# A ring of nine weight pieces, a loop over three experts, and token rows stored in chunks, in a mixture-of-experts stage

## The chip, the core and the metric

The kernel runs on one core of one Trainium2 chip. The metric is the device time of one execution in microseconds (us). The kernel before took 2166.86 us (median of 3 runs, 2165.31 to 2169.81).

## The reference, cut to what matters

The program is a two-layer block (gated linear attention, latent attention, four feed-forward parts), then a second block with a recurrence and a Fourier part, and at its end a layer with 16 experts. The change touches this last layer alone:

```python
def expert_choice_moe(h, w_router, w_gate, w_up, w_down):
    cap = CAPACITY_FACTOR * s // N_EXPERTS            # 2 * 256 // 16 = 32 tokens for each expert
    aff = jax.nn.softmax(h @ w_router, axis=-1)       # 256 tokens x 16 experts
    gate, idx = lax.top_k(transpose(aff), cap)        # each expert chooses its 32 tokens
    xin = h[bidx, idx]
    g = jnp.einsum('becd,edf->becf', xin, w_gate)     # w_gate, w_up: 16 x 1024 x 2048
    u = jnp.einsum('becd,edf->becf', xin, w_up)
    eo = jnp.einsum('becf,efd->becd', jax.nn.silu(g) * u, w_down)   # w_down: 16 x 2048 x 1024
    return zeros.at[bidx, idx].add(gate * eo)
...
x = x + expert_choice_moe(rmsnorm(x), ...);  return rmsnorm(x)
```

The weights are float32: 8.4 MB for each of the three matrices of each expert, 403 MB in all.

## The kernel before

**Pieces and ring.** Each matrix of an expert is loaded in four pieces of 2 MB, so an expert has twelve: pieces 0 to 3 are gate, 4 to 7 up, 8 to 11 down. They are numbered through all experts, n = 0 to 191. Piece n lands in buffer `wide(n % 10)`: nine of the ten buffers lie in the tensor `bulk`, the fifth (index 4) in `keep`. SyncE (SP) issues all loads. From the eleventh on it waits until TensorE (PE) has used the piece that was in the buffer (`moe_used`, L826 to L832), so ten loads are in flight or landed at any time. The first ten loads go out while the part before is still running, each when its buffer's earlier content is dead.

**An expert on PE** (`expert`, L1477 to L1530). Pieces 0 to 7 multiply the 32 gathered tokens (L1495; four column groups of the array side by side). VectorE (DVE) multiplies the two results (L2587), PE transposes the product (L1500) and the gate matrix (L1505), gathers the tokens of the next expert (L1473), and then uses pieces 8 to 11 (L1518). Four more matmuls (L1528) add the expert's rows, scaled and scattered, onto the accumulator `ybank`.

**The gather** (L1467 to L1475) is sixteen matmuls of 32 columns with a one-hot matrix `S1`: for each of eight groups of 128 features and each half of the tokens it loads a 128x128 block of the token rows `xn` as weights. A feature's place is c * 8 + k, so the block of group k is every eighth element of a row. Each float32 matmul is two instructions in the trace, each with its own LDWEIGHTS. The result is copied by DVE to `xe` (L2572), which the next expert's pieces 0 to 7 need.

**Before the first gather.** PE transposes the rows of x back (L1429), ScalarE (ACT) copies them scaled from PSUM to `xn` in four pieces of 128x512 (`xr0` to `xr3`, L1956; the trace gives these copies as L1658, the line of a helper), DVE finds the top 32 scores of each expert (L2551, L2552), and writes the slot of every token for every expert to `slot_rows` (L2565). DVE builds the one-hot matrix of an expert from a column of it (L2578).

**Code.** On PE the first expert stands alone, then a loop of two rounds over five experts, then five experts written out; five times twelve pieces is a whole number of turns of ten buffers. On SP there is a loop of three rounds over 60 loads. On DVE the last expert stands apart: it has no next one to build the one-hot for, to gather or to copy tokens for. ACT and GpSimd (POOL) loop over all experts.

**The end.** After the last expert ACT squares the accumulated rows (L1976) and takes the root (L1982), DVE scales them (L2619), and SP stores four outputs (L835).

Of the kernel before, what the change touches and what calls it, by code (L numbers as in the profile page):

```python
# [28 lines left out]
P = 128  # L29
D = 1024  # L30
KD = D // P
T = 256
TT = T // P
FF = 2816
EPS = 1e-6
HALF = 512
# [22 lines left out]

NE, CAP, FE = 16, 32, 2048  # L60
WIDES = 10
WARM = 8
NJ = P // CAP

# [72 lines left out]
def program(nc, A, out):  # L137
    ctx = ExitStack()
    with ctx:
# [72 lines left out]
        def bank(b):  # L212
            return ps[:, b, :]
# [5 lines left out]

        def slot(s):  # L220
            return wall[:, s * SLOT:(s + 1) * SLOT]

        def wide(b):
            w = (1, 2, 8, 7, None, 4, 6, 3, 0, 5)[b]
            if w is None:
                return keep[:, 2 * KD * T:4 * KD * T]
            return bulk[:, 2 * w * SLOT:2 * (w + 1) * SLOT]
# [136 lines left out]
        def tbank(name):  # L364
            return bank(where[name][1])
# [237 lines left out]
        def v3(off, a, b):  # L603
            return view(off, a * b).rearrange("p (a b) -> p a b", a=a)
# [59 lines left out]
        eout = flat(xT)[:, 0:2 * HALF].rearrange("p (h n) -> p h n", h=2)  # L664
        E0 = 8 * SLOT
        aff = v3(E0, TT, NE)
        slot_rows = v3(E0 + 32, TT, NE)
        S1 = v3(E0 + 72, TT, CAP)
        sge = v3(E0 + 136, TT, P)
        pe_T = v3(E0 + 392, TT, P)  # L670
# [33 lines left out]
        def _(sp):  # L704
# [85 lines left out]
            def expert_load(e, i, n):  # L790

                w = A[("w_gate_2", "w_up_2", "w_down_2")[i // 4]]
                w = w[bass.ds(e, 1)].rearrange("a k n -> (a k) n") if not isinstance(e, int) else w[e]
                if i < 8:
                    src = w.rearrange("(p k) n -> p (k n)", p=P)[:, (i % 4) * 2 * SLOT:(i % 4 + 1) * 2 * SLOT]
                else:
                    src = w.rearrange("(j p b) n -> j p (b n)", j=NJ, p=P)[i - 8]
                sp.dma_start(wide(n % WIDES), src).then_inc(moe_ready[n % WIDES], 16)

            sp.dma_start(ident, A["const"][:, C_ID:C_ID + P]).then_inc(ident_loaded, 16)  # L800
            for t in range(TT):
# [15 lines left out]
            for i in range(12):  # L817
# [8 lines left out]
                if i >= WIDES:  # L826
                    sp.wait_ge(moe_used, i - WIDES + 1)
                expert_load(0, i, i)
            with sp.Fori(0, 3) as q:
                for m in range(60):  # L830
                    sp.wait_ge(moe_used, 60 * q + 12 + m - WIDES + 1)
                    expert_load(5 * q + 1 + m // 12, m % 12, 12 + m)  # L832
            for n, (t, h) in enumerate((t, h) for t in range(TT) for h in range(2)):
                sp.wait_ge(out_done, n + 1)
                sp.dma_start(out[0][t * P:(t + 1) * P, h * HALF:(h + 1) * HALF],  # L835
# [77 lines left out]
        def _(pe):  # L913
# [553 lines left out]
            def gather(e):  # L1467

                pe.wait_ge(onehot_ready, e + 1)
                for k in range(KD):  # L1470
                    for t in range(TT):
                        of_k = xn[:, t, :].rearrange("p (c k) -> p k c", k=KD)[:, k, :]
                        ins = pe.matmul(bank(1)[:, T + k * CAP:T + (k + 1) * CAP], of_k, S1[:, t, :],  # L1473
                                        start=(k == t == 0), stop=(t == TT - 1), skip_group_check=True)
                ins.then_inc(gx_done, 1)  # L1475

            def expert(e, n0, q, last=False):  # L1477

                def landed_wide(i):
                    n = n0 + i  # L1480
                    pe.wait_ge(moe_ready[n % WIDES], 16 * (n // WIDES + 1) + (96 * q if q is not None else 0))
                    return wide(n % WIDES)

                pe.wait_ge(xe_ready, e + 1)
                for i in range(8):
                    half = i // 4
                    if i == 0 and q is not None:
                        pe.wait_ge(hT_ready, e)
                    if i == 4 and q is not None:
                        pe.wait_ge(peT_ready, e)  # L1490
                    w = landed_wide(i).rearrange("p (k n) -> p k n", k=2)
                    for kk in range(2):
                        k = 2 * (i % 4) + kk
                        for j in range(NJ):
                            ins = pe.matmul(ps[j * CAP:(j + 1) * CAP, half, :], xe[:, k, :],  # L1495
                                            w[:, kk, j * HALF:(j + 1) * HALF], start=(k == 0), stop=(k == KD - 1))
                    ins.then_inc(moe_used, 1)
                pe.wait_ge(eh_done, e + 1)
                for b in range(4):
                    ins = pe.transpose(bank(0)[:, b * P:(b + 1) * P],  # L1500
                                       ehid.rearrange("p (q b) -> p b q", b=4)[:, b, :], ident)
                ins.then_inc(tr_done, 1)
                pe.wait_ge(sge_ready, e + 1)
                for t in range(TT):
                    ins = pe.transpose(bank(1)[:, t * P:(t + 1) * P], sge[:, t, :], ident)  # L1505
                ins.then_inc(tr_done, 1)
                if not last:
                    gather(e + 1)
                pe.wait_ge(hT_ready, e + 1)
                if q is not None:  # L1510
                    pe.wait_ge(eo_act, e)
                    pe.wait_ge(eo_dve, e)
                for i in range(8, 12):
                    j = i - 8
                    w = landed_wide(i).rearrange("p (c n) -> p c n", c=4)
                    for h in range(2):
                        for c in range(4):
                            ins = pe.matmul(ps[c * CAP:(c + 1) * CAP, 2 + h, :],  # L1518
                                            ehT[:, c * P + j * CAP:c * P + (j + 1) * CAP],
                                            w[:, c, h * HALF:(h + 1) * HALF], start=(j == 0), stop=(j == NJ - 1))  # L1520
                        if i == 11 and h == 0:
                            ins.then_inc(dn_half, 1)
                    ins.then_inc(moe_used, 1)
                pe.wait_ge(peT_ready, e + 1)
                for h in range(2):
                    pe.wait_ge((eo_act, eo_dve)[h], e + 1)
                    for t in range(TT):
                        ins = pe.matmul(ybank[:, t, h, :], pe_T[:, t, :], eout[:, h, :], start=False, stop=False,  # L1528
                                        skip_group_check=True)
                        ins.then_inc(y_done if h == 0 or t == 0 else cmb_done, 1)  # L1530

            gather(0)
            expert(0, 0, None)
            with pe.Fori(0, 2) as q:
                for r in range(5):
                    expert(5 * q + 1 + r, 12 + 12 * r, q)
            for r in range(5):
                expert(11 + r, 12 + 12 * r, 2, last=(r == 4))


        @block.scalar
        def _(act):
# [109 lines left out]
            def evac(name, dst, src=None, func=ACT.Copy, **kw):  # L1652

                if where[name][2] != "act":
                    return
                act.wait_ge(tile_done, done(name))
                src = tbank(name)[:, 0:T] if src is None else src
                act.activation(dst, src, func, **kw).then_inc(act_out, 1)  # L1658
# [294 lines left out]
                                     bias=small[:, 40 + t:41 + t], accum_out=small[:, 42 + t:43 + t])  # L1953
            ins.then_inc(r_exp, 1)
            for i in range(4):
                evac(f"xr{i}", xn[:, i // 2, (i % 2) * HALF:(i % 2 + 1) * HALF], tbank(f"xr{i}"),  # L1956
                     scale=rcol[:, i // 2:i // 2 + 1])


# [26 lines left out]
        def _(dve):  # L1986
# [563 lines left out]
            for r in range(CAP // 8):  # L2550
# [7 lines left out]
                else:  # L2558
# [3 lines left out]
            dve.tensor_scalar(flat(mask), tbank("slt")[:, 0:TT * NE], -1.0, None, ALU.is_equal).then_inc(dve_out, 1)  # L2562
            dve.wait_ge(*out_of("slt"))
            dve.wait_ge(tile_done, done("cum"))
            dve.scalar_tensor_tensor(out=slot_rows, in0=tbank("cum")[:, 0:TT * NE].rearrange("p (t e) -> p t e", t=TT),  # L2565
                                     scalar=1.0, in1=mask, op0=ALU.add, op1=ALU.mult).then_inc(dve_out, 1)

            def tokens(e):
# [9 lines left out]
                dve.tensor_tensor(S1, slot_rows[:, :, bass.ds(e, 1)].broadcast_to([P, TT, CAP]),  # L2578
                                  iota.unsqueeze(1).broadcast_to([P, TT, CAP]), ALU.is_equal).then_inc(onehot_ready, 1)

            def expert(e, first=False, last=False):
                dve.wait_ge(sge_ready, e + 1)
                if not last:
                    onehot(e + 1)
                dve.wait_ge(moe_used, 12 * e + 8)
                dve.wait_ge(es_done, e + 1)
                dve.tensor_tensor(ehid, esilu, bank(1), ALU.mult).then_inc(eh_done, 1)  # L2587
                if last:
                    dve.wait_ge(tr_done, 2 * NE)
                else:  # L2590
                    dve.wait_ge(gx_done, e + 2)
                if not first:
                    dve.wait_ge(cmb_done, e)
                dve.tensor_copy(flat(pe_T), bank(1)[:, 0:TT * P]).then_inc(peT_ready, 1)
                if not last:
                    tokens(e + 1)
                dve.wait_ge(moe_used, 12 * e + 12)
                dve.tensor_copy(eout[:, 1, :], bank(3)).then_inc(eo_dve, 1)

# [2 lines left out]
            dve.wait_ge(gain2_loaded, 16)  # L2602
            tokens(0)
            expert(0, first=True)
            with dve.Fori(1, NE - 1) as e:
                expert(e)
            expert(NE - 1, last=True)
            for t in range(TT):
                dve.wait_ge(ssq_done, t + 1)
                dve.tensor_scalar(small[:, 16 + t:17 + t], small[:, 16 + t:17 + t], 1.0 / D, EPS, ALU.mult,  # L2610
# [150 lines left out]
```

## Time and profile before

| | |
|---|---|
| time of the three runs | 2165.31, 2166.86, 2169.81 us |
| profiled execution | 2165.59 us, its span 2163.8 us |
| PE busy | 1867.6 us (86%) |
| PE weight loads | 1406.6 us (65%) |
| DVE, ACT, POOL busy | 817.1, 601.0, 128.0 us |
| DMA | 604.32 MB, mean 279 GB/s |
| the chain that ended last | PE 61%, DMA 32%, DVE 4%, ACT 2% |

The span runs from the first instruction to the last; 1.8 us of the profiled execution's time lie outside. The share of busy time is an average over stages of different kind: the layer with the experts begins at about 1238 us, and the page's line of GB/s in 40 slices (54 us each) shows that the memory traffic there is more than twice that of the stages before. The page's "PEclk" is the granted TensorE clock: 9 is full speed (2.4 GHz), and in a short window 0.50 is half of it (1.2 GHz).

### The profile page before, as it was taken

What the parts mean: (1) busy time and instruction counts of PE and PEld (TensorE: products, weight loads), DVE (VectorE), ACT (ScalarE), POOL (GpSimd) and SP (SyncE); (2) the same over time, 40 slices, a digit from 0 to 9 for tenths busy, and PEclk for the clock granted to TensorE, in tenths of its full rate; (3) what the DMA queues carried; (4) which work ended last, traced back from release to release, by engine and by line L of the source; (5) the groups of instructions that cost most, each with busy time, mean ns of one, the idle gap of its engine ahead of it and who ended that gap; (6) DMA issues with size and microseconds to landing.
All of it is one profiled execution on the core that took longest, in us unless ns stands there. A gap on an engine that the chain in (4) does not pass through costs nothing.

```text
span 2163.8 us, 30690 instructions
## 1 busy us (share of the span) xinstructions
PE 1867.6 (86%) x13246; PEld 1406.6 (65%) x13246; DVE 817.1 (38%) x959; ACT 601.0 (28%) x698; POOL 128.0 (6%) x106
## 2 busy tenths in 40 slices
PE   7999998999999999899999997777677677777775
PEld 7999996999999997599999932222222222222221
DVE  6556557755756564766558500000000000000000
ACT  5334546433543354553337300000000000000001
POOL 3100001400000010120002000000000000000000
PEclk9999999999999999999999988778777777877878
DMA  6555451555545554055565899999999999999997
GB/s 232 195 187 171 159 179 38 189 192 184 195 156 192 197 170 131 20 173 169 196 196 175 368 386 427 428 427 428 427 427 428 428 428 427 428 428 428 428 428 305
DMA packets 181648, 604.32 MB, mean 279 GB/s; under 512 B 11936, under 2 KB 139424, under 8 KB 156976
## 3 DMA queue, kind: packets, MB, share of 16 engines
q1 hardware_dynamic: 179216, 600.40, 71.6%
q10 hardware_dynamic: 2080, 1.96, 0.3%
q8 instruction: 79, 1.29, 0.2%
q0 software_dynamic: 256, 0.52, 0.1%
q14 instruction: 17, 0.14, 0.0%
HBM read 601.81 MB, written 1.05 MB: 279 GB/s over the span
## 4 chain that ended last, share of the span: by engine, by line
PE 61%; DMA 32%; DVE 4%; ACT 2%; issue 1%; SPq 0%; DVEq 0%; ACTq 0%
DMA bulk<-in_w_up 24%; PE ps L984 19%; PE ps L996 11%; PE ps L1473 5%; DMA bulk<-in_w_gate 4%; PE ps L1518 3%; PE ps L1148 3%; PE ps L1495 3%; DMA bulk<-in_w_down 2%; PE ps L954 2%; PE ps L1050 1%; PE ps L1051 1%; PE ps L1049 1%; PE ps L1059 1%; PE ps L1061 1%; PE ps L1060 1%
## 5 line engine op out<-in xcount | busy, mean ns | idle before, releaser
L1495 PE MATMUL ps<-bulk,keep 128*32 128x512 f32 x1840 | 296.9, 779 | 206.5 <-DMA bulk<-in_w_up 111.6
L984 PE MATMUL ps<-part,part 128*128 128x256 f32 x3840 | 460.4, 280 | 0.7 <-DVE part L2038 0.7
L984 PEld LDWEIGHTS ps<-part,part 128*128 128x128 f32 x3840 | 456.1, 188 | 1.1 <-DVE part L2038 0.9
L1495 PEld LDWEIGHTS ps<-bulk,keep 128*32 128x32 f32 x1840 | 57.7, 126 | 436.3 <-DMA bulk<-in_w_up 150.2
L2038 DVE TENSOR_TENSOR part<-bulk,part 128x2048 fp32r<-128x2048 f32 x88 | 203.4, 2352 | 253.9 <-ACT part L1582 253.0
L996 PE MATMUL ps<-part,part 128*128 128x256 f32 x2112 | 255.4, 279 | 1.9 <-DVE keep L2140 1.1
L996 PEld LDWEIGHTS ps<-part,part 128*128 128x128 f32 x2112 | 251.6, 188 | 2.3 <-ACT keep L1658 1.3
L2587 DVE TENSOR_TENSOR keep<-keep,ps 128x512 f32<-128x512 f32 x16 | 11.0, 687 | 588.9 <-PE ps L1495 588.9
L1582 ACT ACTIVATE part<-bulk 128x2048 fp32r<-128x2048 f32 x86 | 160.2, 1911 | 255.2 <-DMA bulk<-in_ffn_w_up 255.2
L1518 PE MATMUL ps<-bulk,keep 128*32 128x512 f32 x928 | 134.6, 734 | 13.0 <-DMA bulk<-in_w_down 12.4
L1473 PE MATMUL ps<-bulk,keep 128*128 128x32 f32 x512 | 123.1, 418 | 0.7 <-DVE bulk L2578 0.7
L1473 PEld LDWEIGHTS ps<-bulk,keep 128*128 128x128 f32 x512 | 123.2, 335 | 0.8 <-issue 0.8
L2047 DVE TENSOR_TENSOR part<-bulk,part 128x2048 fp32r<-128x2048 f32 x46 | 105.0, 2299 | 47.5 <-ACT part L1597 47.3
L1597 ACT ACTIVATE part<-bulk 128x2048 fp32r<-128x2048 f32 x49 | 92.7, 1910 | 49.7 <-PE ps L1051 16.7
L2042 DVE TENSOR_TENSOR part<-bulk,part 128x2048 fp32r<-128x2048 f32 x44 | 100.9, 2293 | 4.8 <-ACT part L1587 4.8
L1518 PEld LDWEIGHTS ps<-bulk,keep 128*32 128x32 f32 x928 | 31.6, 131 | 105.6 <-issue 79.8
L1962 ACT ACTIVATE keep<-ps 128x512 f32<-128x512 f32 x16 | 9.6, 597 | 317.7 <-PE ps L1495 317.7
L1964 ACT ACTIVATE keep<-ps 128x512 f32<-128x512 f32 x16 | 9.6, 597 | 314.4 <-PE ps L1500 314.4
L1049 PE MATMUL ps<-part,part 128*128 128x256 f32 x304 | 85.9, 283 | 0.0
L1050 PE MATMUL ps<-part,part 128*128 128x256 f32 x304 | 85.3, 281 | 0.0
L1587 ACT ACTIVATE part<-bulk 128x2048 fp32r<-128x2048 f32 x44 | 83.9, 1906 | 5.2 <-DMA bulk<-in_ffn_w_down 5.2
L1051 PE MATMUL ps<-part,part 128*128 128x256 f32 x304 | 85.0, 279 | 0.0
(284 smaller groups left out, 2060.0 us busy)
## 6 DMA issues: line engine op xcount, KB each, us to landing
bulk<-in_w_gate SPq DMA_DIRECT2D x58, 2048.0 KB, 45.9
bulk<-in_w_down SPq DMA_DIRECT2D x58, 2048.0 KB, 46.2
bulk<-in_w_up SPq DMA_DIRECT2D x57, 2048.0 KB, 41.9
bulk<-in_ffn_w_gate SPq DMA_DIRECT2D x44, 1024.0 KB, 7.3
bulk<-in_ffn_w_up SPq DMA_DIRECT2D x44, 1024.0 KB, 9.8
bulk<-in_ffn_w_down SPq DMA_DIRECT2D x44, 1024.0 KB, 5.0
bulk<-in_w_out SPq DMA_DIRECT2D x16, 1024.0 KB, 4.8
bulk<-in_gla_w_in SPq DMA_DIRECT2D x14, 1024.0 KB, 5.1
```

The costliest lines, as they stand in the source:

```text
L984: ins = pe.matmul(y, w_, x_, start=(k == m == 0), stop=(k == KD - 1 and m == 2))
L996: ins = pe.matmul(yT(d), w_, h_, start=(first and d % 2 == j == m == 0), stop=(last and j == 1 and m == 2), skip_group_check=True)
L1049: pe.matmul(y, w_h, src[0][:, k, :], start=(k == 0), stop=False)
L1050: pe.matmul(y, w_h, src[1][:, k, :], start=False, stop=False)
L1051: ins = pe.matmul(y, w_l, src[0][:, k, :], start=False, stop=(k == KD - 1))
L1473: ins = pe.matmul(bank(1)[:, T + k * CAP:T + (k + 1) * CAP], of_k, S1[:, t, :], start=(k == t == 0), stop=(t == TT - 1), skip_group_check= ...
L1495: ins = pe.matmul(ps[j * CAP:(j + 1) * CAP, half, :], xe[:, k, :], w[:, kk, j * HALF:(j + 1) * HALF], start=(k == 0), stop=(k == KD - 1))
L1518: ins = pe.matmul(ps[c * CAP:(c + 1) * CAP, 2 + h, :], ehT[:, c * P + j * CAP:c * P + (j + 1) * CAP], w[:, c, h * HALF:(h + 1) * HALF], st ...
L1582: act.activation(hi(w_hi(f, b, i)), slot(3 * b + i), ACT.Copy).then_inc(gu_hi, 1)
L2038: dve.tensor_tensor(hi(slot(3 * b + i)), slot(3 * b + i), as32(w_hi(f, b, i)), ALU.subtract).then_inc(gu_split, 1)
L2042: dve.tensor_tensor(hi(slot(3 * b + 2)), slot(3 * b + 2), as32(w_hi(f, b, 2)), ALU.subtract).then_inc(dn_split, 1)
L2047: dve.tensor_tensor(hi(mslot(key)), mslot(key), as32(mix_hi_part(key)), ALU.subtract).then_inc(mix_split, 1)
```

## The change

Three things are changed.

- The ring has ten buffers for pieces 0 to 9 only, and nine from piece 10 on: piece n >= 10 lands in buffer (n - 10) % 9. The tenth buffer is used once. SP waits, from piece 12 on, for the use of the piece nine numbers back. Three experts (36 pieces) are now a whole number of turns, so PE loops five rounds over three experts, and SP five rounds over 36 loads. `load_turn` counts on which turn of its buffer a piece is.
- No expert stands apart at the end. The last one also builds a one-hot matrix, gathers and copies tokens for an expert 16 that doesn't exist; `slot_rows` has a seventeenth, unwritten column for it, and nothing reads the result.
- ACT writes `xn` by chunks: it reads PSUM with a step of eight elements and writes runs of 64, so a feature's place is k * 128 + c, and the gather's weight block is 128 elements in a row.

```diff
+RING = 9
...
+        def wide_of(n):
+            return n if n < WIDES else (n - WIDES) % RING
+        def load_turn(n):
+            return sum(wide_of(a) == wide_of(n) for a in range(n + 1))
...
-        slot_rows = v3(E0 + 32, TT, NE)
+        slot_rows = v3(E0 + 32, TT, NE + 1)
...
-                sp.dma_start(wide(n % WIDES), src).then_inc(moe_ready[n % WIDES], 16)
+                sp.dma_start(wide(wide_of(n)), src).then_inc(moe_ready[wide_of(n)], 16)
...
-            with sp.Fori(0, 3) as q:
-                for m in range(60):
-                    sp.wait_ge(moe_used, 60 * q + 12 + m - WIDES + 1)
-                    expert_load(5 * q + 1 + m // 12, m % 12, 12 + m)
+            with sp.Fori(0, 5) as q:
+                for m in range(36):
+                    sp.wait_ge(moe_used, 36 * q + 12 + m - RING + 1)
+                    expert_load(3 * q + 1 + m // 12, m % 12, 12 + m)
...
-                        of_k = xn[:, t, :].rearrange("p (c k) -> p k c", k=KD)[:, k, :]
-                        ins = pe.matmul(bank(1)[:, T + k * CAP:T + (k + 1) * CAP], of_k, S1[:, t, :],
+                        ins = pe.matmul(bank(1)[:, T + k * CAP:T + (k + 1) * CAP], xn[:, t, k * P:(k + 1) * P], S1[:, t, :],
...
-                    pe.wait_ge(moe_ready[n % WIDES], 16 * (n // WIDES + 1) + (96 * q if q is not None else 0))
-                    return wide(n % WIDES)
+                    pe.wait_ge(moe_ready[wide_of(n)], 16 * load_turn(n) + (36 // RING * 16 * q if q is not None else 0))
+                    return wide(wide_of(n))
...
-                if not last:
-                    gather(e + 1)
+                gather(e + 1)
...
-            with pe.Fori(0, 2) as q:
-                for r in range(5):
-                    expert(5 * q + 1 + r, 12 + 12 * r, q)
-            for r in range(5):
-                expert(11 + r, 12 + 12 * r, 2, last=(r == 4))
+            with pe.Fori(0, 5) as q:
+                for r in range(3):
+                    expert(3 * q + 1 + r, 12 + 12 * r, q)
...
-                evac(f"xr{i}", xn[:, i // 2, (i % 2) * HALF:(i % 2 + 1) * HALF], tbank(f"xr{i}"),
+                by_k = xn[:, i // 2, :].rearrange("t (k c) -> t k c", k=KD)[:, :, (i % 2) * P // 2:(i % 2 + 1) * P // 2]
+                evac(f"xr{i}", by_k, tbank(f"xr{i}").rearrange("t (c k) -> t k c", k=KD),
...
-                if not last:
-                    onehot(e + 1)
+                onehot(e + 1)
...
-                if not last:
-                    tokens(e + 1)
+                tokens(e + 1)
...
-            with dve.Fori(1, NE - 1) as e:
+            with dve.Fori(1, NE) as e:
                 expert(e)
-            expert(NE - 1, last=True)
```

How the instructions now stand is shown at two places. The first is TensorE at the end of the program, the last expert; before, from its pieces 4 to 7 on:

```order
L1495 MATMUL ps<-bulk,keep 32x512 x24
L1500 MATMUL ps<-keep 128x128 x4
L1505 MATMUL ps<-keep,bulk 128x128 x2
L1518 MATMUL ps<-bulk,keep 32x512 x32
L1528 MATMUL ps<-keep,bulk 128x512 x4
L139 UNCONDITIONAL_BRANCH
```

The same place after the change, the last of the three experts of the loop (the line numbers are those of the changed file):

```order
L1502 MATMUL ps<-bulk,keep 32x512 x16
L1507 MATMUL ps<-keep 128x128 x4
L1512 MATMUL ps<-keep,bulk 128x128 x2
L1477 REGISTER_ALU
L1480 MATMUL ps<-bulk,keep 128x32 x16
L1524 MATMUL ps<-bulk,keep 32x512 x16
L1488 REGISTER_ALU
L1524 MATMUL ps<-bulk,keep 32x512 x16
L1534 MATMUL ps<-keep,bulk 128x512 x4
L1540 REGISTER_ALU
L1540 COMPARE_AND_BRANCH
L140 UNCONDITIONAL_BRANCH
```

A gather (sixteen matmuls, 32 instructions in the trace) now stands between the transposes and the pieces 8 to 11 of the last expert too. The second place is SyncE's queue, the loads of pieces 22 to 24, where the two rings part; before:

```order
L798 DMA bulk<-in_w_down 128x4096
L831 REGISTER_ALU
L798 ISA
L798 DMA bulk<-in_w_down 128x4096
L831 REGISTER_ALU
L798 ISA
L798 DMA keep<-in_w_gate 128x4096
```

And after the change:

```order
L806 DMA bulk<-in_w_down 128x4096
L839 REGISTER_ALU
L806 ISA
L806 DMA keep<-in_w_down 128x4096
L839 REGISTER_ALU
L806 ISA
L806 DMA bulk<-in_w_gate 128x4096
```

The buffer in `keep` comes round after nine pieces instead of ten. The order of the loads and the instructions around each are the same.

## Rows read from the trace of the kernel before

**Rows 1.** The page: memory traffic in 40 slices of the span.

```profile
GB/s 232 195 187 171 159 179 38 189 192 184 195 156 192 197 170 131 20 173 169 196 196 175 368 386 427 428 427 428 427 427 428 428 428 427 428 428 428 428 428 305
```

**Rows 2.** Stretches: us, engines busy, granted clock, DMA share, GB/s.

```profile
1240.00:1242.00 2.00, 2.00 (x10) 2.00 (x9) 0.00 (x0) 0.00 (x0) 0.00 (x0) 0.53 1.00 426
...
1246.00:1248.00 2.00, 1.41 (x10) 0.58 (x13) 0.56 (x2) 0.00 (x0) 0.00 (x0) 0.50 0.39 164
1248.00:1250.00 2.00, 2.00 (x12) 0.39 (x8) 0.00 (x0) 0.00 (x0) 0.00 (x0) 0.50 0.00 0
1250.00:1252.00 2.00, 2.00 (x20) 0.50 (x16) 0.00 (x0) 0.00 (x0) 0.00 (x0) 0.91 0.33 74
1252.00:1254.00 2.00, 2.00 (x24) 0.60 (x20) 0.00 (x0) 0.00 (x0) 0.00 (x0) 1.00 0.83 303
...
1254.00:2142.00 888.00, 646.04 (x3680) 246.54 (x3676) 34.94 (x76) 28.06 (x47) 11.33 (x30) 0.78 1.01 428
```

**Rows 3.** The chain that ended last: start us, us, what.

```profile
1234.63 1.79 PE ps L1451 x16
...
1238.53 7.81 PE ps L1473 x32
...
1246.91 15.68 PE ps L1495 x128
...
1264.10 0.22 PE ps L1505 x2
1264.32 7.56 PE ps L1473 x32
...
1366.84 0.43 PE ps L1505 x2
1367.26 7.43 PE ps L1473 x32
```

**Rows 4.** Weight loads in short stretches: mean ns after the bar.

```profile
L1419 PEld LDWEIGHTS ps<-keep 128*128 128x128 f32 x19 | 2.3, 192 | 0.0
...
L1473 PEld LDWEIGHTS ps<-bulk,keep 128*128 128x128 f32 x32 | 7.7, 334 | 0.8 <-issue 0.8
...
L1473 PEld LDWEIGHTS ps<-bulk,keep 128*128 128x128 f32 x32 | 7.7, 335 | 0.0
```

**Rows 5.** Timeline: ScalarE's last copy to the token rows, SyncE's loads.

```profile
1234.66 0.69 ACT L1658 ACTIVATE keep<-ps,keep 128x512 f32<-128x512 f32 x1 [0.21 <-PE ps L1429]
...
1225.14 27.49 SPq L798 DMA_DIRECT2D bulk<-in_w_down  x4
1254.18 2.04 SPq L798 DMA_DIRECT2D bulk<-in_w_gate  x2
```

**Rows 6.** The page's DMA issues, and SyncE's waits (total, times, longest us).

```profile
bulk<-in_w_gate SPq DMA_DIRECT2D x58, 2048.0 KB, 45.9
...
SPq L798 <- PE ps L1495: 439.5, 122, 24.5
SPq L798 <- PE ps L1518: 242.1, 60, 12.9
```

**Rows 7.** Timeline of TensorE, DVE at the end of the last expert.

```profile
2136.14 0.38 PE L1505 MATMUL ps<-keep,bulk 128*128 128x128 f32 x2
...
2140.97 3.45 PE L1518 MATMUL ps<-bulk,keep 128*32 128x512 f32 x16 [2.06 <-DMA bulk<-in_w_down]
...
2145.84 1.92 PE L1518 MATMUL ps<-bulk,keep 128*32 128x512 f32 x16 [1.42 <-DMA bulk<-in_w_down]
...
2150.70 2.94 PE L1518 MATMUL ps<-bulk,keep 128*32 128x512 f32 x16 [2.94 <-DMA bulk<-in_w_down]
...
2153.69 0.69 DVE L2598 COPY keep<-ps 128x512 f32<-128x512 f32 x1 [16.70 <-PE ps L1518]
...
2156.09 0.15 DVE L2610 TENSOR_SCALAR keep<-keep 128x1 f32<-128x1 f32 x1 [1.71 <-ACT keep L1976]
```

More of the change, by code:

```diff
@@ L1471, in gather, with expert @@
                     for t in range(TT):
-                        of_k = xn[:, t, :].rearrange("p (c k) -> p k c", k=KD)[:, k, :]
-                        ins = pe.matmul(bank(1)[:, T + k * CAP:T + (k + 1) * CAP], of_k, S1[:, t, :],
+                        ins = pe.matmul(bank(1)[:, T + k * CAP:T + (k + 1) * CAP], xn[:, t, k * P:(k + 1) * P], S1[:, t, :],
                                         start=(k == t == 0), stop=(t == TT - 1), skip_group_check=True)
                 ins.then_inc(gx_done, 1)
-            def expert(e, n0, q, last=False):
+            def expert(e, n0, q):
                 def landed_wide(i):
                     n = n0 + i
-                    pe.wait_ge(moe_ready[n % WIDES], 16 * (n // WIDES + 1) + (96 * q if q is not None else 0))
-                    return wide(n % WIDES)
+                    pe.wait_ge(moe_ready[wide_of(n)], 16 * load_turn(n) + (36 // RING * 16 * q if q is not None else 0))
+                    return wide(wide_of(n))
                 pe.wait_ge(xe_ready, e + 1)
@@ L2564, in _ @@
             dve.wait_ge(tile_done, done("cum"))
-            dve.scalar_tensor_tensor(out=slot_rows, in0=tbank("cum")[:, 0:TT * NE].rearrange("p (t e) -> p t e", t=TT),
+            dve.scalar_tensor_tensor(out=slot_rows[:, :, 0:NE], in0=tbank("cum")[:, 0:TT * NE].rearrange("p (t e) -> p t e", t=TT),
                                      scalar=1.0, in1=mask, op0=ALU.add, op1=ALU.mult).then_inc(dve_out, 1)
@@ L2579, in onehot, with expert @@
                                   iota.unsqueeze(1).broadcast_to([P, TT, CAP]), ALU.is_equal).then_inc(onehot_ready, 1)
-            def expert(e, first=False, last=False):
+            def expert(e, first=False):
                 dve.wait_ge(sge_ready, e + 1)
-                if not last:
-                    onehot(e + 1)
+                onehot(e + 1)
                 dve.wait_ge(moe_used, 12 * e + 8)
@@ L2587, in expert @@
                 dve.tensor_tensor(ehid, esilu, bank(1), ALU.mult).then_inc(eh_done, 1)
[L2588 to L2591, printed above, removed]
+                dve.wait_ge(gx_done, e + 2)
                 if not first:
```

## The prediction

> **What bounds the kernel now.** I read the page's line of memory traffic first. From slice 25 to slice 39 it stands at 427 to 428 GB/s [rows 1], so the experts' stage is a stream of weights. The view by stretches says it exactly: from 1254 to 2142 us the DMA share is 1.01 at 428 GB/s, while the granted clock averages 0.78 and PE has idle time [rows 2]. A piece of 2048 KB is 2.097 MB, so it takes 2.097 / 428 = 4.90 us of the stream. Nothing done to PE, DVE or ACT inside this stretch shortens it; the time moves only if the stream starts earlier, stops in between, or if what follows its last piece changes.
>
> So I read both ends. At the start the DMA share is 0.39 in 1246:1248, 0 in 1248:1250, 0.33 in 1250:1252 and 0.83 in 1252:1254 [rows 2]: the engines stand idle for 1.22 + 2.00 + 1.34 + 0.34 = 4.9 us. The first ten pieces have landed, and load 10 waits for the first piece to be used. The chain says what that use waits for: the first gather, 32 instructions in 7.81 us from 1238.53, then a short copy, then piece 0 from 1246.91 [rows 3]. Piece 0 takes about 3.4 us, as it runs at the half clock; SP's group of loads 8 to 11 is spread out by this wait and load 12 goes out at 1254.18 [rows 5]. At the other end the last piece is started at 2150.70, and everything from there to the end of the span, 2163.8 - 2150.7 = 13.1 us, follows it without overlap [rows 7].
>
> **The change part by part.**
>
> *Token rows in chunks, the first gather.* This is the one edit on the path that sets the end. A record of the gather (one LDWEIGHTS and its matmul) costs 7.81 / 32 = 0.244 us here, and 7.56 / 32 = 0.236 and 7.43 / 32 = 0.232 later [rows 3]. Its LDWEIGHTS takes 334 to 335 ns whether the stretch is mostly at the full clock or at the half one, while a 128x128 LDWEIGHTS of adjacent elements takes 192 [rows 4]. The strided read is the limit, so the edit takes it away. What replaces it: at the full clock 16 records on adjacent weights take 1.79 us, 0.112 each, and two others 0.22, 0.11 each; at the half clock those same two take 0.43, 0.215 each [rows 3]. The clock falls within 1240:1242, whose mean is 0.53 [rows 2]: 0.06 of 0.50 is 6% of 2 us at full, so it falls at about 1240.12. In 1240.12 - 1238.53 = 1.59 us 14 records fit at 0.112; the other 18 take 18 x 0.215 = 3.87 us. Sum 5.46, against 7.81: 2.35 us less. The bounds are 32 x 0.215 = 6.88 (clock low from the start: 0.93 less) and 32 x 0.112 = 3.58 (4.23 less); below both stands no gain at all, if 128-column loads stay at 0.244. I take 2.4, since the clock's fall comes before the gather has got far and what precedes it is unchanged.
>
> Piece 0 is then used 2.4 us earlier, load 10 goes out 2.4 us earlier, and as the engines were idle for 4.9 us the stream takes up all of it: 2.5 us of idleness remain. Every later landing moves by as much. The gain could at most be the whole 4.9.
>
> The other 15 gathers become shorter too, by 0.6 us (half clock) to 4 us (full). PE waits for pieces there, so they are worth nothing.
>
> *ACT's copies.* They now read PSUM with a step of eight and write runs of 64. Their last ends at 1235.35 [rows 5] and PE needs it at 1238.53, which leaves 3.2 us; before the last two ACT waited for PE as well. Each of the four took 0.69. No row here shows this read, so the bounds are 0.69 (cost 0) and, by the only strided-to-adjacent ratio in the rows, 0.244 / 0.112 = 2.2 times, 1.5 us: four of them are then 3.3 us longer in all, most of it absorbed by ACT's own waits of 1.15 and 0.21 us before the last two. Cost nought, or at most some tenths. I take 0. The Trainium skill (SBUF — State Buffer, Door 1: The DMA port swizzle) says that reads crossing to a new 16-byte line each time pay a penalty, and that PSUM's lines are 8 bytes, so a strided read there is slow. The first half agrees with the LDWEIGHTS at 335 against 192 ns [rows 4]; the second half speaks against this edit, and no run yet shows it for ACT.
>
> *Nine buffers.* Loads 10 and 11 wait as before. Load 12 now waits for four used pieces instead of three, and so on for each. The stream stays fed if load n is issued before load n - 1 is done. Count from the use of piece 0: load 10 starts about 1 us later, load 11 is done at 1 + 2 x 4.9 = 10.8. Load 12 needs the fourth use, three pieces on. Pieces 0 to 7 took 15.68 us [rows 3], 3.4 for the first and 1.75 for each other, so it comes at 5.3; with all at the half clock 3 x 3.4 = 10.2. Both are in time. Load 17 needs piece 8, which comes after the transposes and the gather: about 12 + 1.7 + 6 + 2 = 22 against 1 + 7 x 4.9 = 35. Later, SP's longest wait for a use is 24.5 us, and this is the one before piece 0; in the down pieces it is 12.9 [rows 6], while eight outstanding pieces are 39 us of stream. The median from issue to landing, 45.9 us, should fall by one piece to about 41. Cost 0.
>
> *Loops.* PE has four jumps back instead of one, SP four instead of two. PE's jumps lie behind the combine of an expert, where it then waits for pieces; SP's lie in 39 us of slack. DVE leaves its loop after its last copy at 2154.38 and is next wanted at 2156.09 [rows 7], 1.7 us of cover, and a jump costs less than that or eats into this alone. Cost 0.
>
> *The last expert's gather.* It adds 32 records between L1505, which ends at about 2136.5, and piece 8 (the transposed product is copied by ACT beside it). All times here move together, so I reckon in those of before. The gather takes 3.6 to 6.9 us, say 5.5, so piece 8 starts at 2142.0 instead of 2137.0. Pieces 9 and 10 have then landed (2140.97) or nearly so (2145.84), and piece 11 lands at 2150.70 [rows 7]. With piece 8 at 3.45 (half) and 9 and 10 at 1.92: 2142.0 + 3.45 + 1.92 + 1.92 = 2149.3. PE has caught up 1.4 us before the last landing. Cost 0. If the cover fails (gather 6.9 and all four pieces at 3.45) the last use ends at 2136.5 + 6.9 + 13.8 = 2157.2 instead of 2153.64, 3.6 us later. The 17th column of `slot_rows`, the one-hot and the token copy for it are 0.2 and 0.4 us on DVE while it waits.
>
> *The clock at the end.* The last piece took 2.94 us, between 1.92 at the full and 3.45 at the half clock [rows 7]. How it falls in another execution isn't in my hands; with the four combining matmuls it is worth -2 to +1.5 us. Expected 0, and it goes into the range.
>
> **Sum.** 2165.59 - 2.4 = 2163.2 for an execution like the profiled one, which is 1.3 us under the median of the runs shown. Against that median: 2166.86 - 2.4 = 2164.5 us, 0.11% less. A measurement of this kernel tells 0.2% (4.3 us) from no change, so the likeliest case is one that can't be told from none.
>
> **The rivals.**
>
> *A: the adjacent weights load at one pace at either clock.* Then the gather takes 3.6 to 3.7 us wherever the clock falls, and the gain is 4.2: 2162.7. For it: the strided LDWEIGHTS doesn't care for the clock. Against it: the two records of L1505 that take 0.22 at one level take 0.43 at the other [rows 3], though their matmuls are of 128 columns where the gather's are of 32, so the matmul and not the load may be what doubles. The Trainium skill (TensorE: Matmul & The Clock Gate, LDWEIGHTS) gives the load's time as its columns over 1.2, 107 ns for 128, at no particular level of the clock. By that rule the gather would be 32 x 0.107 = 3.4 us and rival A would hold.
>
> *B: the start gives nothing.* ACT's strided copies take over 2 us each (3 times the present) and end when the shorter gather would begin, or the gather isn't faster: 2166.9. For it: the cover is only 3.2 us. Against it: the loads at 192 ns, and ACT's pace of 512 elements in 0.69 us, slow enough to leave a strided read room.
>
> *C: slower, the last gather is exposed.* Place: between L1505 and piece 8 of the last expert. If a record stays at 0.236, the gather is 7.5 us, and with four pieces at 3.45 the last use ends at 2136.5 + 7.5 + 13.8 = 2157.8, 4.2 us late, and the start gives nothing: 2171.1. The point from which it decides: gather and four pieces together over 2153.64 - 2136.5 = 17.1 us. For it: there was no such work here before. Against it: PE that works without a break gets its clock back, as at 1250 [rows 2], and then needs 7.5 + 3.45 + 3 x 1.92 = 16.7.
>
> **How the numbers follow.** Main case 0.50, A 0.22, B 0.16, C 0.12. Main spreads by the gather's bounds and the clock at the end from 2161.5 to 2167.5; A from 2160.5 to 2165. Within A somewhat under half, and of the main case a third, lies below 2162.5 (-0.2%): 0.10 + 0.17, in all 0.27 with nothing from the others. Above 2171.2 (+0.2%) lies half of C and a little of B and of what the median of few runs does: 0.10. The rest, 0.63, can't be told from no change. Range: 2160.8 to 2169, which leaves out the lowest of A and most of C.
>
> **What would show it.** First gather: 32 records in about 5.5 us, 0.112 each and then 0.215 (3.6 speaks for A, over 7 for B and C), LDWEIGHTS near 192 ns. The idle stretch of the DMA queue after 1246 shorter by what the gather loses, and the last landing earlier by the same. ACT's four copies under 2 us each. DMA share 1.01 from there on, landing in about 41 us. In the last expert a wait for the DMA before its last piece; if there is none, C. I am wrong if the stream shows gaps in the loop, if the piece rate isn't 4.90 us, or if the stretch before 1238 us has moved.

## The result and the profile after

The changed kernel takes 2158.34 us (median of 11 runs, 2157.13 to 2162.15) against 2166.86 us before (median of 11, 2163.48 to 2170.17). The ratio is 0.9963 with a 95% interval of 0.9956 to 0.9971: 8 us or 0.37% faster, clear of noise and below the range that was forecast. The profiled execution took 2158.08 us, its span 2156.3; before it was 2165.59 and 2163.8. So 7.5 us of difference are there to be found between two traces. All executions compared here ran in one state, except one of the twelve of the run with chunks alone, which took 2792.91 us at a granted clock of 0.587 and is left out of its ratio.

The page after, whose line of traffic answers to [rows 1], and the page's line of the queue that fetches instructions:

```profile
GB/s 223 196 195 164 162 188 27 191 198 190 195 157 180 199 173 141 20 160 163 188 198 203 334 391 428 427 429 429 429 428 428 429 429 428 428 429 429 429 428 342
...
q8 instruction: 55, 0.90, 0.2%
```

The stream of weights runs at the same 427 to 429 GB/s. Only the last slice stands apart: 342 instead of 305. The second line is the surprise. On the page of before it reads:

```profile
q8 instruction: 79, 1.29, 0.2%
```

The queue moved 79 packets before and moves 55 now: 24 packets, 0.39 MB, fewer. The forecast doesn't mention this line; it is 0.2% of the traffic.

The stretches after, at both ends of the stream, answer to [rows 2] (columns as there):

```profile
1246.00:1248.00 2.00, 1.41 (x9) 0.40 (x12) 0.56 (x2) 0.00 (x0) 0.00 (x0) 0.50 0.45 188
1248.00:1250.00 2.00, 2.00 (x16) 0.47 (x12) 0.00 (x0) 0.00 (x0) 0.00 (x0) 0.67 0.04 16
1250.00:1252.00 2.00, 2.00 (x24) 0.60 (x20) 0.00 (x0) 0.00 (x0) 0.00 (x0) 1.00 0.74 139
...
2140.00:2142.00 2.00, 2.00 (x12) 0.56 (x16) 0.00 (x0) 0.00 (x0) 0.00 (x0) 0.55 1.04 442
2142.00:2144.00 2.00, 1.46 (x8) 0.00 (x0) 0.00 (x0) 0.00 (x0) 0.00 (x0) 0.60 0.48 205
```

And the end of the stream in the kernel before, which the prediction did not look at:

```profile
2140.00:2142.00 2.00, 1.03 (x8) 0.38 (x12) 0.00 (x0) 0.00 (x0) 0.00 (x0) 0.81 1.03 434
2142.00:2144.00 2.00, 2.00 (x12) 0.22 (x4) 0.00 (x0) 0.00 (x0) 0.00 (x0) 0.50 0.65 279
2144.00:2146.00 2.00, 0.58 (x8) 0.16 (x8) 0.00 (x0) 0.00 (x0) 0.00 (x0) 0.84 0.54 229
2146.00:2148.00 2.00, 1.76 (x16) 0.26 (x8) 0.00 (x0) 0.00 (x0) 0.00 (x0) 1.00 0.44 188
2148.00:2150.00 2.00, 0.00 (x0) 0.00 (x0) 0.00 (x0) 0.00 (x0) 0.00 (x0) 1.00 0.23 98
```

Before, the stream ran its last 8 us at about half its rate: some of the 16 DMA engines had finished at 2142 and others worked until 2150. After, all finish within about 2 us. TensorE starts the last piece 0.47 us after the last packet of the stream in both traces (2150.23 and 2150.70 before, 2144.37 and 2144.84 after), so it is the slowest engine that sets the end.

The chain after (start us, us, what) answers to [rows 3], and its last rows to [rows 7]:

```profile
1239.11 7.02 PE ps L1480 x32
...
1263.47 0.22 PE ps L1512 x2
1263.69 4.12 PE ps L1480 x32
...
1307.59 0.43 PE ps L1512 x2
1308.01 6.67 PE ps L1480 x32
...
2144.84 1.92 PE ps L1524 x16
2146.76 2.79 PE ps L1534 x6
```

With these rows the 7.5 us can be laid out:

| part | before | after | difference |
|---|---|---|---|
| first gather starts | 1238.53 | 1239.11 | +0.6 |
| it takes | 7.81 | 7.02 | -0.8 |
| first packet of load 10, the restart of the stream | 1251.56 | 1250.92 | -0.6 (with both rows above) |
| from there to the start of the last piece on PE | 899.1 | 893.9 | -5.2 |
| from that start to the end of the span | 13.1 | 11.5 | -1.6 |

The first two rows are contained in the third; the 0.4 us that they leave is piece 0, used sooner as the clock was back earlier (0.67 against 0.50 in 1248:1250). The last row is the clock: the last piece took 1.92 instead of 2.94 us and the combine 2.79 instead of 3.42. It differs from one execution to the next. What had no place in the forecast is the fourth row: the same 182 pieces took 5 us less.

### The profile page after: what moved, and what is told of

Its sections match the earlier page's. It is cut to its first block, busy times and chain, and to the rows that moved or that the text cites. A ratio compares the mean times of both kernels' runs of the same rounds, so it can differ in the third digit from the quotient of the medians.

```text
span 2156.3 us, 30791 instructions
## 1 busy us (share of the span) xinstructions
PE 1831.8 (85%) x13278; PEld 1368.7 (63%) x13278; DVE 816.8 (38%) x961; ACT 601.2 (28%) x698; POOL 127.9 (6%) x106
## 4 chain that ended last, share of the span: by engine, by line
PE 58%; DMA 34%; DVE 5%; ACT 3%; issue 1%; SPq 0%; DVEq 0%; ACTq 0%
DMA bulk<-in_w_up 22%; PE ps L992 20%; PE ps L1004 11%; DMA bulk<-in_w_down 6%; DMA bulk<-in_w_gate 6%; PE ps L1156 3%; PE ps L1524 3%; PE ps L1502 3%; PE ps L1480 2%; PE ps L962 2%; PE ps L1058 1%; PE ps L1057 1%; PE ps L1059 1%; PE ps L1173 1%; PE ps L1041 1%; PE ps L1067 1%
## 5 line engine op out<-in xcount | busy, mean ns | idle before, releaser
L1502 PE MATMUL ps<-bulk,keep 128*32 128x512 f32 x1872 | 294.0, 760 | 190.2 <-DMA bulk<-in_w_up 113.6
L1524 PE MATMUL ps<-bulk,keep 128*32 128x512 f32 x864 | 126.5, 730 | 38.4 <-DMA bulk<-in_w_down 38.4
L1480 PE MATMUL ps<-bulk,keep 128*128 128x32 f32 x544 | 86.9, 329 | 0.7 <-DVE bulk L2583 0.7
L1480 PEld LDWEIGHTS ps<-bulk,keep 128*128 128x128 f32 x544 | 86.8, 254 | 0.8 <-issue 0.8
## 6 DMA issues: line engine op xcount, KB each, us to landing
bulk<-in_w_gate SPq DMA_DIRECT2D x59, 2048.0 KB, 40.5
```

Source lines behind the costliest of these rows:

```text
L1480: ins = pe.matmul(bank(1)[:, T + k * CAP:T + (k + 1) * CAP], xn[:, t, k * P:(k + 1) * P], S1[:, t, :], start=(k == t == 0), stop=(t == TT ...
L1524: ins = pe.matmul(ps[c * CAP:(c + 1) * CAP, 2 + h, :], ehT[:, c * P + j * CAP:c * P + (j + 1) * CAP], w[:, c, h * HALF:(h + 1) * HALF], st ...
```

## The experiments

In the traces I read three things for each kernel: the instruction fetches (packets of queue 8, 16 KB each) after 1250 us, the length of the stream from the restart to its last packet, and how long before its end four of the sixteen DMA engines had run out. The table at the end has them all. A restart is the first packet after the queue's idle stretch. Ratios are to the kernel before, run beside each kernel; "us less" is worked out from the ratio and 2167 us. The packets also show what a fetch looks like. In the kernel before it takes 0.94 to 1.11 us. A bulk packet that starts as the fetch ends, taken to be the next on that engine, takes 1.10 us on average instead of 0.61 to 0.63; each of the 30 fetches between 1254 and 2130 us has one. The durations of successive fetches repeat with a period of eight, as if they went round eight engines. Between 6 and 3.2 us before the stream's last packet 7.8 bulk packets are in flight on average, which is eight engines at work; in the changed kernel it is 15.6.

**Chunked token rows alone.** The kernel before, with two edits:

```diff
-                        of_k = xn[:, t, :].rearrange("p (c k) -> p k c", k=KD)[:, k, :]
-                        ins = pe.matmul(bank(1)[:, T + k * CAP:T + (k + 1) * CAP], of_k, S1[:, t, :],
+                        ins = pe.matmul(bank(1)[:, T + k * CAP:T + (k + 1) * CAP], xn[:, t, k * P:(k + 1) * P], S1[:, t, :],
...
-                evac(f"xr{i}", xn[:, i // 2, (i % 2) * HALF:(i % 2 + 1) * HALF], tbank(f"xr{i}"),
+                by_k = xn[:, i // 2, :].rearrange("t (k c) -> t k c", k=KD)[:, :, (i % 2) * P // 2:(i % 2 + 1) * P // 2]
+                evac(f"xr{i}", by_k, tbank(f"xr{i}").rearrange("t (c k) -> t k c", k=KD),
```

> The kernel before with the token rows in chunks alone; ring of ten, loop over five and experts apart stay. Three theories. Theory F (fetches): the stream of weights got 5 us shorter because 24 of 34 instruction fetches of 16 KB, which ran on the same DMA engines all through it, are gone, as a loop over three experts is not fetched again. Theory R (ring): it got shorter because with nine buffers the sixteen DMA engines drift apart less, so that they end together. Theory G (gather): the shorter gathers are what counts. F and R expect only the earlier start here: 1 to 2 us less than before (ratio about 0.9993), 34 fetches as before, and a last 8 us of the stream at half its rate. G expects 6 us or more less (0.997).

Measured: 2165.4 us, ratio 0.9987 (0.9978 to 0.9997). That is 2.8 us less, with an interval of 0.6 to 4.8. The 79 packets are still there, and so is the ragged end:

```profile
q8 instruction: 79, 1.29, 0.2%
...
1236.89 5.65 PE ps L1472 x32
...
2138.00:2140.00 2.00, 1.09 (x12) 0.13 (x4) 0.00 (x0) 0.00 (x0) 0.00 (x0) 1.00 0.79 336
2140.00:2142.00 2.00, 0.00 (x0) 0.00 (x0) 0.00 (x0) 0.00 (x0) 0.00 (x0) 1.00 0.52 221
2142.00:2144.00 2.00, 1.97 (x16) 0.47 (x16) 0.00 (x0) 0.00 (x0) 0.00 (x0) 0.73 0.46 197
2144.00:2146.00 2.00, 0.84 (x4) 0.00 (x0) 0.00 (x0) 0.00 (x0) 0.00 (x0) 0.50 0.27 115
```

This is the one edit that the forecast priced, and it does what the forecast said: the gather takes 5.65 us where 5.46 was reckoned, and 2.4 us was the gain expected. Theory G falls: the gathers don't shorten the stream.

**The ring and the loop, with the old gather.** The changed kernel with those two edits taken back.

> The changed kernel with the token rows and the gather as they were before: ring of nine, loop over three, no expert apart. F and R expect the stream's gain without the earlier start: 5 to 6 us less than before (ratio 0.9972 to 0.9978), 10 fetches after 1208 us, and a stream that ends within 2 us on all engines. G expects no change from before, within 1.5 us.

Measured: 2160.69 us, ratio 0.9969 (0.9959 to 0.9979), 6.7 us less. The gather takes its old time and the stream is short. Its page, chain and stretches:

```profile
q8 instruction: 55, 0.90, 0.2%
...
1241.34 7.82 PE ps L1481 x32
...
2144.00:2146.00 2.00, 2.00 (x20) 0.48 (x16) 0.00 (x0) 0.00 (x0) 0.00 (x0) 0.98 0.90 385
2146.00:2148.00 2.00, 1.51 (x16) 0.24 (x8) 0.00 (x0) 0.00 (x0) 0.00 (x0) 1.00 0.41 172
```

So most of the gain comes from what the forecast had priced at nothing. This run doesn't tell the ring from the loop.

**The loop written out.** The changed kernel, all of it, but on PE:

```diff
-            with pe.Fori(0, 5) as q:
-                for r in range(3):
-                    expert(3 * q + 1 + r, 12 + 12 * r, q)
+            for r in range(15):
+                expert(1 + r, 12 + 12 * r, 0)
```

> The changed kernel with TensorE's loop over three experts written out fifteen times; the ring of nine, the gather and everything on the other engines stay. F expects the gain of the stream to go: about 30 instruction fetches spread over it, a last stretch of some us at half rate, and a time 1 to 3 us below before (ratio 0.9986 to 0.9995). R expects the time of the changed kernel, 8 us below before (0.9963), and a stream that ends together.

Measured: 2162.82 us, ratio 0.999 (0.998 to 0.9999); its interval lies wholly above that of the changed kernel (0.9956 to 0.9971). The work, its order, the buffers and the waits are those of the changed kernel, and the stream's 5 us are gone:

```profile
q8 instruction: 78, 1.28, 0.2%
...
2140.00:2142.00 2.00, 2.00 (x19) 0.45 (x15) 0.00 (x0) 0.00 (x0) 0.00 (x0) 0.78 0.46 197
2142.00:2144.00 2.00, 2.00 (x24) 0.59 (x20) 0.00 (x0) 0.00 (x0) 0.00 (x0) 1.00 0.46 197
2144.00:2146.00 2.00, 0.74 (x8) 0.00 (x0) 0.00 (x0) 0.00 (x0) 0.00 (x0) 1.00 0.34 139
```

Theory R falls here: the ring has nine buffers, and the engines end as raggedly as with ten. PE waited 2.18 us for the last piece, so it is the landing that came late. And as PE's code is all that differs, the queue of 78 packets against 55 is PE's.

**Traffic of the same size put back.** The changed kernel with, on ACT, for each expert:

```diff
+            def extra(e):
+                for i in range(2):
+                    act.dma_start(wide(9)[i:i + 1, :], A["w_gate_2"][0][2 * i:2 * i + 2, :].rearrange("(a k) n -> a (k n)", a=1)).then_inc(extra_in, 16)
...
             with act.Fori(1, NE) as e:
+                act.wait_ge(extra_in, 32 * e)
+                extra(e)
```

> The changed kernel with 32 extra transfers of 16 KB (two for each expert, issued by ScalarE into the buffer that is free after piece 9, read by nobody): the traffic of the missing fetches put back without their code. F expects 3 to 7 us more than the changed kernel (ratio to before 0.998 to 0.9995) if they fall on few DMA engines, 1 to 2 us more if they are spread over all, and a ragged end of the stream. R expects the changed kernel's time, 0.9963.

Measured: 2176.51 us, ratio 1.0052 (1.0039 to 1.0065), 18 us more than the changed kernel: far outside what F expected. The stretches at the end say why:

```profile
q10 hardware_dynamic: 2144, 2.49, 0.4%
...
2140.00:2142.00 2.00, 0.02 (x4) 0.02 (x4) 0.00 (x0) 0.00 (x0) 0.00 (x0) 1.00 0.63 270
2142.00:2144.00 2.00, 2.00 (x12) 0.56 (x16) 0.00 (x0) 0.00 (x0) 0.00 (x0) 0.56 0.12 49
2144.00:2146.00 2.00, 1.40 (x8) 0.00 (x0) 0.55 (x1) 0.00 (x0) 0.00 (x0) 0.58 0.06 25
...
2158.00:2160.00 2.00, 1.22 (x12) 0.12 (x4) 0.00 (x0) 0.00 (x0) 0.00 (x0) 1.00 0.06 25
```

For 16 us a share of about 0.06, one sixteenth, is busy at 25 GB/s: a single engine. Each of the 32 transfers is one packet of 16 KB that takes 0.61 to 0.62 us, 19.6 us in all, and the stream is 18.4 us longer than the changed kernel's, so about all of them fell on that engine. They are 0.52 MB of 604, 0.1% of the traffic, and cost 0.8% of the time. So the expectation had the mechanism and not the spread. The run shows that it is the slowest engine that counts; it doesn't show what a fetch costs, as its packets are on other terms.

**Five experts, three times.** The kernel before (ring of ten, old gather), with the last five experts folded into the loop; on DVE the last expert is folded in too, as in the changed kernel. PE's part of the edit:

```diff
-            with pe.Fori(0, 2) as q:
+            with pe.Fori(0, 3) as q:
                 for r in range(5):
                     expert(5 * q + 1 + r, 12 + 12 * r, q)
-            for r in range(5):
-                expert(11 + r, 12 + 12 * r, 2, last=(r == 4))
```

> The kernel before (ring of ten, strided gather) with its last five experts folded into the loop: three rounds over five experts on TensorE, and the last expert like the others on all engines. Theory F says that it is the size of the loop's body that counts: a body of five experts is fetched again in each round, so some 30 fetches remain, the stream of weights stays at about 898 us, and the time is that of before within 1.5 us (ratio 0.9995 to 1.0005). Its rival, that the written-out end was what had to be fetched, expects about 10 to 20 fetches fewer and 2 to 5 us less (0.9977 to 0.999).

Measured: 2165.11 us, ratio 0.9992 (0.9983 to 1.0001), 1.7 us less and within noise of none. The page has 81 packets in the queue:

```profile
q8 instruction: 81, 1.33, 0.3%
...
2102.19 47.89 DMA bulk<-in_w_down
2150.08 0.04 issue
2150.12 1.93 PE ps L1518 x16
```

The ratio lies between the two expectations; the packets decide. It was not the written-out end: a loop over five is fetched again in every round, as much as straight code. The last expert's extra gather is here the strided one, 7.65 us at 2134.69, and PE works without a break up to the last piece. Even so the chain above puts the start of that piece down to its landing: the last packet ends at 2149.67 and PE starts 0.45 us later, as in the other runs. That is as near as any run came to rival C, and it did not come about.

**Half the dose.** The changed kernel with three rounds of the loop and the last six experts written out.

> The changed kernel with three rounds of TensorE's loop over three experts instead of five, and the last six experts written out: half the dose of fetches. F expects 10 + 12 = 22 fetches after 1208 us, between one and two more on each of eight DMA engines, each worth 1.6 to 1.9 us there: the stream at 895.5 to 897.5 us, between the changed kernel (893.4) and the one written out (897.8), and 2 to 3.5 us more than the changed kernel (ratio to before 0.9972 to 0.9979). A theory in which the loop as such matters expects either end of these.

Measured: 2161.21 us, ratio 0.9973 (0.9963 to 0.9983); the page has 66 packets. The stream took 897.0 us, between the two. The fetches stop at 1427 us and begin again at 1806, with the written-out experts.

**More matmuls ahead of the first gather.** The changed kernel with one more 128-column matmul before the slot counts and three after, while PE waits for DVE:

```diff
+            for i in range(3):
+                pe.matmul(bank(0)[:, 0:P], ident, ident, start=True, stop=True)
```

> The changed kernel with four more 128-column matmuls on TensorE (their result is not read), one before and three after the slot counts, where it waits for VectorE before the first gather. If they keep the clock at full speed through the gather, it takes 3.7 us instead of 7.0, the idle stretch of the DMA queue falls from 3.8 to about 0.5 us and the kernel gets 1.5 to 3.5 us faster than the changed one (ratio to before 0.9947 to 0.9956). If the clock falls all the same, as the gather's own matmuls have only 32 columns, nothing changes (0.9963).

Measured: 2159.14 us, ratio 0.9966 (0.9953 to 0.9979). In its profile the gather took 4.31 us and the DMA queue was idle for 0.5 us, but the gather began at 1240.04. I ran it again beside the changed kernel.

**The changed kernel again, a ring of six, and those matmuls again.** The ring of six has the buffers of the changed kernel up to piece 9, then six; PE loops fifteen rounds over one expert, and SP has the second expert's loads written out and then loops fourteen rounds over 12 loads.

> The changed kernel once more, beside the next two on one chip. All theories: ratio to before 0.9963 within 0.001; ten fetches after 1208 us, and a stream of weights that all DMA engines end within 2 us.

> The changed kernel with a ring of six buffers from piece 10 on and TensorE's loop over one expert. F: the loop's body is fetched once, some four fetches fewer than the changed kernel's ten, which is worth at most one of 1.6 to 1.9 us on the last DMA engine, if six outstanding pieces (29 us of stream) cover the longest time in which no buffer is given back: 0 to 2 us less than the changed kernel (ratio to before 0.9954 to 0.9963), the DMA share 1.01 throughout, 25 to 28 us from issue to landing. R (a shallower ring lets the engines drift less) expects a further gain by the end of the stream alone. If six are too few, the DMA share falls under 1 in each expert after its eighth piece, and it is some us for each of the 15 experts slower (over 1.005).

> The changed kernel with the four more matmuls ahead of the first gather, a second time. In the first run its gather took 4.3 us instead of 7.0 and the DMA queue was hardly idle, but its time was 0.9966 of before. If the earlier start is real, it is 1 to 3 us below the changed kernel beside it (0.995 to 0.996); if what it saves is lost ahead of the gather, or the gather's time differs as much from one execution to the next, the two are the same within 1 us.

Measured, in this order: 2157.34 us (0.9961, 0.9947 to 0.9974), 2158.93 us (0.9964, 0.9951 to 0.9976), 2158.17 us (0.9958, 0.9945 to 0.9972). The three can't be told apart, so neither the ring of six nor the matmuls are shown to beat the changed kernel. In the profile of the second run with the extra matmuls the gather took 5.32 us; whether they keep the clock up stays open. The ring of six settles the ring: 26 us from issue to landing instead of 41, and the same rate and length of the stream.

```profile
bulk<-in_w_up SPq DMA_DIRECT2D x63, 2048.0 KB, 26.4
...
q8 instruction: 51, 0.84, 0.2%
...
1400.00:2100.00 700.00, 482.06 (x2840) 164.25 (x2840) 27.18 (x60) 20.90 (x35) 9.10 (x24) 0.80 1.01 429
```

All profiles together, from the packets of the traces (the stream is from the restart to the last packet):

| kernel | fetches after 1250 | stream, us | four engines out before its end, us | first gather: start, us |
|---|---|---|---|---|
| before | 31 | 898.7 | 7.4 | 1238.5, 7.8 |
| chunks alone | 31 | 898.7 | 7.2 | 1236.9, 5.7 |
| written out | 30 | 898.3 | 6.5 | 1238.0, 5.4 |
| five, three times | 33 | 899.2 | 7.6 | 1237.4, 7.8 |
| half the dose | 18 | 897.0 | 5.5 | 1239.9, 5.5 |
| changed | 7 | 893.4 | 1.8 | 1239.1, 7.0 |
| changed, again | 7 | 893.3 | 1.7 | 1241.3, 5.4 |
| ring and loop, old gather | 7 | 893.7 | 1.9 | 1241.3, 7.8 |
| ring of six, loop of one | 3 | 893.0 | 1.6 | 1236.9, 5.5 |
| more matmuls | 7 | queue never empty | 2.3 | 1240.0, 4.3 |
| more matmuls, again | 7 | 893.8 | 2.3 | 1241.8, 5.3 |
| extra traffic | 7 | 911.8 | 20.3 | 1237.3, 6.7 |

Four kernels with 30 to 33 fetches have a stream of 898 to 899 us, and all with 3 to 7 fetches and no added traffic one of 893 to 894, whatever their ring and gather; the half dose lies between. From 7 to 31 fetches is 24, three for each of eight engines, and 5.3 us: 1.8 us a fetch on its engine. What the packets themselves show is 1.06 us for the fetch and about 0.49 more for the bulk packet behind it, 1.55; the other 0.2 to 0.3 us I can't name. That they go round eight engines is read off the period, the 7.8 packets in flight and the ragged end; no trace gives a packet's engine.

## Why the prediction was wrong, point by point

**The loops: cost 0.** This is the step that failed. I asked what four jumps cost PE and SP, found slack for them, and didn't ask where the code comes from. A body of three experts is fetched once (the changed kernel's last fetch is at 1428.6 us, 716 us before the stream ends), one of five in every round, and the written-out experts once each; before, a 16 KB fetch went out every 30 us or so, the last at 2139.6. Each sets one DMA engine back by about 1.8 us, and the stream of weights has no spare time on any engine. Worth 5 us in the two profiles; between the written-out run and the changed kernel 4.5 us by their medians and 5.8 us by their ratios (0.9990 against 0.9963).

**"Nothing inside the stretch shortens it."** This belongs to the same step. I took the mean share of 1.01 and the mean rate as the bound. The bound is the engine with the most work; the mean of 428 GB/s hid that some engines carried more than others. That the mean stayed at 428 all the same fits with the others running ahead to their share of later pieces, as four of them ended 7.4 us early. The ragged end after 2142 us was in the trace of before: 0.65, 0.54, 0.44 and 0.23 of the engines over 8 us, 4.3 us of idle time, nearly the size of the gain.

**The first gather: 2.35 us less.** The mechanism held, and the size where the clock fell about as reckoned. At the half clock 6.67 us for 32 records is 0.208 each (0.215 reckoned); at the full one, in the last gather (clock 1.00), 3.66 us is 0.114, where 0.112 was taken. The 4.12 us at 1263.69 is a gather with the clock full for part of it (0.83 on average). Where chunks alone were changed the gather took 5.65 against 5.46, and the kernel got 2.8 us faster (0.6 to 4.8). In the changed kernel's own profile the gather took 7.02, 0.8 us less and just past the bound of 6.88, since the clock fell about as it began: the mean of 1238:1240 is 0.77, where it was full before. The forecast held that what precedes the gather would not change; it began 0.6 us later, and its start differs from one execution to the next. The stream restarted 0.6 us earlier in that profile, and between the ratios with and without the edit lie 1.3 us (0.9963, 0.9969; both intervals are wider than that), so the changed kernel doesn't show the 2.4 us. The rival that adjacent weights load at one pace at either clock (A) falls by these rows: 3.66 and 6.67 us. The weight loads say it too, here at the half clock:

```profile
L1480 PEld LDWEIGHTS ps<-bulk,keep 128*128 128x128 f32 x32 | 6.9, 333 | 0.0
```

In the last gather, at the full clock, their median is 192 ns. So "near 192" held at the full clock alone. The two strided rows that the prediction took for a mostly full and a half clock were read at 0.60 and 0.50; what it drew from them holds all the same, as the seventeen strided gathers of the run with the old gather take 7.7 us each from the start of the first weight load to the end of the last, at a clock between 0.50 and 0.81. By the same measure the changed kernel's gathers take 3.65 us at the full clock and 6.95 at the half one. So the edit gives much where the clock is full and little where it is half.

**ACT's copies: cost 0.** Right. With the strided read from PSUM they take what they took:

```profile
1234.83 0.69 ACT L1662 ACTIVATE keep<-ps,keep 128x512 f32<-128x512 f32 x1 [0.21 <-PE ps L1437]
```

The Trainium skill (SBUF — State Buffer, Door 1: The DMA port swizzle) says that PSUM's lines are 8 bytes and that an access pattern there that isn't contiguous slows matmuls much. The prediction held this rule against an edit of ACT's read; there it doesn't show, with 0.69 us for 128x512 float32 at a step of eight or of one.

**Nine buffers: cost 0.** Right, with the landing at 40.5 us (41 forecast), and the ring of six keeps the stream fed too.

**The last expert's gather: cost 0.** Right. In the changed kernel PE waited 1.38 us for the DMA before the last piece, and the gather took 3.66 us, at the full clock:

```profile
2128.82 3.66 PE L1480 MATMUL ps<-bulk,keep 128*128 128x32 f32 x32
...
2144.84 1.92 PE L1524 MATMUL ps<-bulk,keep 128*32 128x512 f32 x16 [1.38 <-DMA bulk<-in_w_down]
```

**The clock at the end.** Priced at -2 to +1.5 us; it was -1.6 in the profile, and it differs from one execution to the next. None of the rivals named the fetches, so the range, built from them, was too narrow on the fast side.

## What to carry to other kernels

When a kernel is bound by DMA, count what else uses its engines, instruction fetches above all, and ask for each engine and not for the mean: a stream that ends raggedly names the imbalance. A change that makes a loop's body smaller or larger is a change of traffic; find on the page whether the body is fetched once or in every round before pricing its jumps at nothing. Small transfers can fall on one engine and add up there, however little they are in the total: here 32 of one row each did.

## What the runs showed of the hardware

- A PE loop over three experts was not fetched again after its first round; one over five was in each round (55 and 81 packets in the queue). Written out, an expert is about two fetches of 16 KB (30 for fifteen), so the bodies are about six and ten; where between them the limit lies wasn't tried.
- An instruction fetch of 16 KB took 0.94 to 1.11 us in the kernel before, against 0.61 to 0.63 for a weight packet of the same size, and the weight packet taken to be behind it took 1.10 on average.
- 32 DMAs of one 16 KB row each made the stream end on one busy engine and delayed the kernel by 18 us.
- The 32 weight loads of a gather on adjacent float32 weights took 3.65 us at the full clock and 6.95 at the half one, one load of 128 columns 192 and 333 ns. With a step of eight elements between the weights they took 7.7 us at any mean clock from 0.50 to 0.81, one load 312 to 339 ns.
- The first gather starts anywhere between 1236.9 and 1241.3 us in the profiles without added matmuls, though PE's code before it is the same. The granted clock ahead of it differs: from 1232 to 1236 it averages 1.00 where the gather starts at 1236.9 (chunks alone) and 0.50 where it starts at 1241.3 (changed, again).
